# Probabilities instead of values as the stationary operand of the attention's value products

## What was changed

Before, 65 columns of values with the 63 that follow were the stationary operand, and 512 probabilities streamed, one matmul for each key tile. After, each head's 128 x 128 block of probabilities is the stationary operand and 65 value columns stream: four matmuls for each key tile, of which each writes its 65 columns of psO, with queries on partitions. psO is then copied whole (128 x 260, float32) into OT, and VectorE reads OT directly in the normalization. The transposes back, their buffer psN with its semaphores for this use, and the zeroed 64 columns behind the values go.

```diff
                         e = (i * 2 + g) * 65
-                        v = {"sel": VAf, "cmp": VCf, "win": VWj[p], "swa": V2j[p]}[ps.kind][:, e:e + 128]
-                        mm = PE.matmul(psO[ps.idx % 2][:], v, pr[:, h2 * 512:(h2 + 1) * 512], start=(i == 0), stop=(i == ps.n - 1))
+                        v = {"sel": VAf, "cmp": VCf, "win": VWj[p], "swa": V2j[p]}[ps.kind][:, e:e + 65]
+                        for h in range(4):
+                            mm = PE.matmul(psO[ps.idx % 2][:, 65 * h:65 * h + 65], pr[:, h2 * 512 + 128 * h:h2 * 512 + 128 * h + 128], v,
+                                           start=(i == 0 and h == 0), stop=(i == ps.n - 1 and h == 3))
                     mm.then_inc(o_done, 1)
...
-                        if w.kind == "norm":
-                            PE.wait_ge(evacuated, w.ps.idx + 1)
-                            if w.no:
-                                PE.wait_ge(n_free, w.no)
-                            for h in range(4):
-                                mm = PE.transpose(trv[:, h, 0:65], OT[w.ps.idx % NOT][0:65, h * 128:(h + 1) * 128], ident[0:65, 0:65])
-                            mm.then_inc(n_full, 1)
-                        elif w.kind == "band":
+                        if w.kind == "band":
...
-            OT = [sbD(f"OT{i}", [128, 512], BF16) for i in range(NOT)]
+            OT = [sbD(f"OT{i}", [128, 4, 65], F32) for i in range(NOT)]
...
-                def normalize(ps, no):
+                def normalize(ps):
                     kind = {"cmp": 0, "sel": 1, "win": 2, "swa": 3}[ps.kind]
-                    DVE.wait_ge(n_full, no + 1)
+                    o = OT[ps.idx % NOT]
+                    DVE.wait_ge(evacuated, ps.idx + 1)
...
-                        chained(DVE.tensor_scalar(rs4[:], trv[:, :, 64], 1e-30, None, ALU.max))
+                        chained(DVE.tensor_scalar(rs4[:], o[:, :, 64], 1e-30, None, ALU.max))
...
-                        DVE.tensor_tensor(ntmp, trv[:, :, 0:64], fb, ALU.mult).then_inc(n_free, 1)
-                        DVE.wait_ge(n_free, no + 1)
+                        chained(DVE.tensor_tensor(ntmp, o[:, :, 0:64], fb, ALU.mult))
...
-                        if ps.idx >= NOT:
-                            DVE.wait_ge(n_full, plan.norm_of[ps.idx - NOT] + 1)
-                        DVE.tensor_copy(OT[ps.idx % NOT][0:65, :], psO[ps.idx % 2][0:65, :]).then_inc(evacuated, 1)
+                        DVE.tensor_copy(OT[ps.idx % NOT][:].rearrange("p h e -> p (h e)"), psO[ps.idx % 2][:, 0:260]).then_inc(evacuated, 1)
```

More of the change, by code:

```diff
@@ L81, in __init__ @@
                  Work("fin", j=NOWN - 1, half=0), Work("fin", j=NOWN - 1, half=1))
-        self.norm_of, self.band_of, self.trb_of, self.fin_of, self.fcopy_after = {}, {}, {}, {}, {}
+        self.band_of, self.trb_of, self.fin_of, normed = {}, {}, {}, set()
         nn = nm = 0
         for ps in self.passes:
-            assert ps.idx < NOT or ps.idx - NOT in self.norm_of
+            assert ps.idx < NOT or ps.idx - NOT in normed
             for w in [w for ws in ps.then for w in ws]:
-                if w.kind in ("norm", "fin"):
+                if w.kind == "norm":
+                    normed.add(w.ps.idx)
+                elif w.kind == "fin":
                     w.no, nn = nn, nn + 1
-                    if w.kind == "norm":
-                        self.norm_of[w.ps.idx] = w.no
-                    else:
-                        self.fin_of[w.j, w.half] = w.no
+                    self.fin_of[w.j, w.half] = w.no
                 elif w.kind in ("band", "trb"):
@@ L98, in __init__ @@
                         self.trb_of[w.j, w.g] = w.no
-                elif w.kind == "fcopy":
-                    self.fcopy_after[w.j] = nn
     def run(self, kind, j, g, n):
@@ L270, in build @@
         sbP, psP = maker(esP)
-        VAf = sbP("VAf", [128, NCH * 130 + 64], BF16)
-        VA = VAf[:, 0:NCH * 130].rearrange("p (t g e) -> p t g e", g=2, e=65)
+        VAf = sbP("VAf", [128, NCH * 130], BF16)
+        VA = VAf[:].rearrange("p (t g e) -> p t g e", g=2, e=65)
         GS = sbP("GS", [128, 16, 24], F32)
-        VCf = sbP("VCf", [128, 8 * 130 + 64], BF16)
-        VC = VCf[:, 0:8 * 130].rearrange("p (t g e) -> p t g e", g=2, e=65)
+        VCf = sbP("VCf", [128, 8 * 130], BF16)
+        VC = VCf[:].rearrange("p (t g e) -> p t g e", g=2, e=65)
         band = sbP("band", [128, 8, 256], BF16)
@@ L355, in pool @@
                 POOL.dma_start(out=WK[:], in_=w_K.ap()).then_inc(wk_in, 16)
-                POOL.memset(VAf[:, NCH * 130:], 0.0).then_inc(init_done, 1)
                 POOL.memset(VA[:, :, :, 64:65], 1.0).then_inc(init_done, 1)
@@ L361, in pool @@
                 POOL.memset(VCf[:], 0.0).then_inc(init_done, 1)
-                POOL.wait_ge(init_done, 5)
+                POOL.wait_ge(init_done, 4)
                 POOL.memset(VC[:, :, :, 64:65], 1.0).then_inc(init_done, 1)
@@ L815, in stage_d @@
             KWj = [sbD(f"KWj{p}", [128, 2, 640], BF16) for p in range(2)]
-            VWj = [sbD(f"VWj{p}", [128, 5 * 130 + 64], BF16) for p in range(2)]
+            VWj = [sbD(f"VWj{p}", [128, 5 * 130], BF16) for p in range(2)]
             K2j = [sbD(f"K2j{p}", [128, 2, 256], BF16) for p in range(2)]
-            V2j = [sbD(f"V2j{p}", [128, 2 * 130 + 64], BF16) for p in range(2)]
+            V2j = [sbD(f"V2j{p}", [128, 2 * 130], BF16) for p in range(2)]
             atj = [sbD(f"atj{p}", [128, 310], BF16) for p in range(2)]
@@ L835, in stage_d @@
             psN, psM = psD("psN"), psD("psM")
-            trv = psN[:].bitcast(BF16)[:, 0:264].rearrange("p (h e) -> p h e", h=4)
             trf = psN[:].bitcast(BF16).rearrange("p (m c) -> p m c", m=8)
@@ L874, in pool @@
             def pool():
-                for p in range(2):
-                    POOL.memset(VWj[p][:, 650:714], 0.0).then_inc(d_zero, 1)
-                    POOL.memset(V2j[p][:, 260:324], 0.0).then_inc(d_zero, 1)
                 for g in range(2):
@@ L897, in vw_load @@
                 def vw_load(j):
-                    SP.dma_start(out=VWj[j % 2][:, 0:650], in_=vw_d.ap()[:, j].rearrange("p t g e -> p (t g e)")).then_inc(win_in[j % 2], 16)
+                    SP.dma_start(out=VWj[j % 2][:], in_=vw_d.ap()[:, j].rearrange("p t g e -> p (t g e)")).then_inc(win_in[j % 2], 16)
                 def swa_load(j):
@@ L904, in swa_load @@
                                  in_=qs_d.ap().rearrange("(r d) t -> d r t", d=64)[:, :, 128 * j:128 * j + 128]).then_inc(swa_in[p], 16)
-                    SP.dma_start(out=V2j[p][:, 0:260], in_=v2_d.ap()[:, j].rearrange("p t g e -> p (t g e)")).then_inc(swa_in[p], 16)
+                    SP.dma_start(out=V2j[p][:], in_=v2_d.ap()[:, j].rearrange("p t g e -> p (t g e)")).then_inc(swa_in[p], 16)
                 def at_load(j):
@@ L1020, in values @@
                         PE.wait_ge(evacuated, ps.idx - 1)
-                    if pi == 0 and ps.kind == "win" and ps.j == ps.g == 0:
-                        PE.wait_ge(d_zero, 4)
                     PE.wait_ge(exp_done, q + 1)
@@ L1065, in pe @@
                             PE.wait_ge(fcopied, 2 * w.j + w.half + 1)
-                            PE.wait_ge(n_free, w.no)
+                            if w.no:
+                                PE.wait_ge(n_free, w.no)
                             for c4 in range(4):
@@ L1086, in chained @@
                     DVE.wait_ge(step, steps[0])
-                def normalize(ps, no):
+                def normalize(ps):
                     kind = {"cmp": 0, "sel": 1, "win": 2, "swa": 3}[ps.kind]
-                    DVE.wait_ge(n_full, no + 1)
+                    o = OT[ps.idx % NOT]
+                    DVE.wait_ge(evacuated, ps.idx + 1)
                     if kind == 3:
                         DVE.wait_ge(esink_done, 1)
-                        chained(DVE.tensor_tensor(rs4[:], trv[:, :, 64], esink[:, 4 * ps.g:4 * ps.g + 4], ALU.add))
+                        chained(DVE.tensor_tensor(rs4[:], o[:, :, 64], esink[:, 4 * ps.g:4 * ps.g + 4], ALU.add))
                     else:
-                        chained(DVE.tensor_scalar(rs4[:], trv[:, :, 64], 1e-30, None, ALU.max))
+                        chained(DVE.tensor_scalar(rs4[:], o[:, :, 64], 1e-30, None, ALU.max))
                     chained(DVE.reciprocal(fac[:], rs4[:]))
@@ L1104, in normalize @@
                             DVE.wait_ge(fcopied, 2 * (ps.j - 2) + 2)
-                        DVE.tensor_tensor(acc, trv[:, :, 0:64], fb, ALU.mult).then_inc(n_free, 1)
-                        DVE.wait_ge(n_free, no + 1)
-                    else:
-                        DVE.tensor_tensor(ntmp, trv[:, :, 0:64], fb, ALU.mult).then_inc(n_free, 1)
-                        DVE.wait_ge(n_free, no + 1)
+                        chained(DVE.tensor_tensor(acc, o[:, :, 0:64], fb, ALU.mult))
+                    else:
+                        chained(DVE.tensor_tensor(ntmp, o[:, :, 0:64], fb, ALU.mult))
```

(11 more changed lines are left out.)

## What the kernel has to compute

```
sc = einsum('bqgrd,bngd->bgrqn', qc, kc) * scale + bias
p  = exp(sc - m) / sum(exp(sc - m))            # masked; with a sink in the second part
o  = einsum('bgrqn,bngd->bqgrd', p, v)
...
out = gs[..., 0:1] * oc + gs[..., 1:2] * o_s + gs[..., 2:3] * o_w
```

## Baseline

| what | value |
|---|---|
| median of 3 executions | 2753.74 us (2753.06 to 2756.05) |
| profiled execution, span of the slowest core | 2750.2 us |
| spans of the 8 cores | 2725.0 to 2750.2 us |
| mean granted TensorE clock of the cores | 0.981 to 0.984 |
| TensorE matmul busy | 2602.0 us (95%), 16288 matmuls |
| TensorE weight load busy | 1457.1 us (53%) |
| VectorE busy | 948.7 us (34%) |
| ScalarE busy | 1699.7 us (62%) |

### Profiler output for the unedited kernel

One profiled execution on the slowest core, in us unless ns is written; L12 is line 12 of the kernel. 1 busy time (PEld: TensorE's weight loads), 2 busy tenths in 40 slices (PEclk: granted clock), 3 DMA queues, 4 the chain that ended last, 5 costly groups with the idle time before them and its releaser, 6 DMA issues.

```text
span 2750.2 us, 49101 instructions; the slowest of 8 cores (2725.0 to 2750.2 us)
## 1 busy us (share of the span) xinstructions
PE 2602.0 (95%) x16288; PEld 1457.1 (53%) x16288; DVE 948.7 (34%) x2319; ACT 1699.7 (62%) x1892; POOL 87.6 (3%) x183
## 2 busy tenths in 40 slices
PE   7999898977999999999999999999979989999998
PEld 3554454433444444434434343433358868888887
DVE  4766573145543333213223030300014462233222
ACT  4444441135788888898898989899924433333222
POOL 0000000010100000000000000000000000000000
PEclk9999999989999999999999999999989999999999
DMA  8899987845433222202200000000163443011100
GB/s 229 224 239 239 242 222 175 196 73 80 69 57 50 51 49 43 48 15 42 37 9 15 9 15 10 6 5 5 69 226 100 131 138 124 32 40 42 45 16 32
DMA packets 218574, 237.06 MB, mean 86 GB/s; under 512 B 110544, under 2 KB 193616, under 8 KB 209216
## 3 DMA queue, kind: packets, MB, share of 16 engines
q1 hardware_dynamic: 189200, 169.91, 21.9%
q0 software_dynamic: 29056, 63.85, 12.4%
q10 hardware_dynamic: 80, 0.16, 0.0%
HBM read 223.22 MB, written 73.20 MB: 108 GB/s over the span
## 4 chain that ended last, share of the span: by engine, by line
PE 82%; DMA 6%; DVE 5%; SPq 3%; issue 3%; ACT 1%; DVEq 0%; POOL 0%; ACTq 0%; POOLq 0%
PE psS L1010 21%; PE psO L1029 19%; PE pG L1404 5%; PE pZ L1427 4%; PE pU L1427 4%; PE pG L1318 4%; PE psS L1012 3%; DMA xq<-xb 3%; PE pU L1404 3%; PE p_v L599 2%; PE pZ L1343 2%; PE pU L1330 2%; SPq L407 2%; PE p_vcn L570 1%; PE p_st L550 1%
## 5 line engine op out<-in xcount | busy, mean ns | idle before, releaser
L963 ACT ACTIVATE PT<-psS 128x1024 bf16<-128x1024 f32 x1216 | 1169.2, 1012 | 165.5 <-PE psS L1012 139.4
L1010 PE MATMUL psS<-QA,KT 127*128 127x512 bf16 (+1 forms) x2176 | 667.6, 378 | 2.7 <-ACT PT L963 1.6
L1029 PE MATMUL psO<-PT,VAf 128*128 128x512 bf16 x2176 | 648.5, 379 | 7.3 <-DVE OT L1151 6.4
L1151 DVE CAST OT<-psO 65x512 bf16<-65x512 f32 x128 | 87.9, 687 | 809.4 <-PE psO L1029 790.3
L1029 PEld LDWEIGHTS psO<-PT,VAf 128*128 128x128 bf16 x2176 | 211.3, 98 | 270.1 <-issue 16.5
L1010 PEld LDWEIGHTS psS<-QA,KT 127*128 127x128 bf16 (+1 forms) x2176 | 153.3, 96 | 352.7 <-issue 317.8
L498 DVE SCALAR_TENSOR_TENSOR uTw<-xq,gn,rs 128x512 bf16<-128x512 f32 x256 | 172.5, 747 | 131.7 <-ACT rs L463 123.1
L454 ACT ACTIVATE WQ<-xq 128x2048 bf16<-128x2048 f32 x64 | 121.3, 1909 | 118.7 <-DMA xq<-xb 118.6
L1593 DVE TENSOR_TENSOR GH<-yT 128x512 bf16<-128x512 bf16 x128 | 54.2, 424 | 316.4 <-ACT yT L1509 316.4
L1404 PE MATMUL pG<-u,W1m 128*128 128x256 bf16 x1376 | 158.6, 273 | 0.0
L1012 PE MATMUL psS<-uTw,ident 128*128 128x512 bf16 x384 | 148.5, 387 | 0.0
(11 more groups left out here) (221 smaller groups left out, 2882.4 us busy)
## 6 DMA issues: line engine op xcount, KB each, us to landing
xq<-xb SPq DMA_DIRECT2D x64, 1024.0 KB, 11.1
w_d<-w_m POOLq DMA_DIRECT2D x64, 256.0 KB, 4.5
xoE<-xT_own SPq DMA_DIRECT2D x8, 1024.0 KB, 6.3
W1m<-w_d POOLq DMA_DIRECT2D x2, 4096.0 KB, 22.0
ht_d<-xoE SPq DMA_DIRECT2D x8, 1024.0 KB, 5.4
KT<-w_d POOLq DMA_DIRECT2D x2, 4096.0 KB, 13.8
QA<-qn_d SPq DMA_DIRECT2D x88, 64.0 KB, 2.4
xoE<-ht_d SPq DMA_DIRECT2D x5, 1024.0 KB, 5.7
```

The lines of the kernel that those rows point to most:

```text
L963: ACT.activation(probs(ps, pi), psS[q % 2][:, 0:ps.width(pi), :].rearrange("p a c -> p (a c)"), AF.Exp).then_inc(exp_done, 1)
L1010: mm = PE.matmul(psS[q % 2][:, h2, :], lhsT, rhs, start=True, stop=not biased)
L1029: mm = PE.matmul(psO[ps.idx % 2][:], v, pr[:, h2 * 512:(h2 + 1) * 512], start=(i == 0), stop=(i == ps.n - 1))
L1151: DVE.tensor_copy(OT[ps.idx % NOT][0:65, :], psO[ps.idx % 2][0:65, :]).then_inc(evacuated, 1)
```

## On the chip

The kernel now needs 1.4% less time.

| what | before | after |
|---|---|---|
| median | 2754.7 us (4 executions) | 2708.5 us (4 executions, 2706.7 to 2738.6) |
| ratio to before | | 0.986, 95% interval 0.983 to 0.990 |
| profiled execution, span of the slowest core | 2750.2 us | 2707.4 us |
| attention stage, start of the first exp to start of the last, median of the 8 cores | 1429.0 us (1427.7 to 1432.3) | 1382.4 us (1381.3 to 1386.3) |

What follows compares the result with a forecast made beforehand. TensorE and ScalarE were taken to limit the attention stage in turn, ScalarE in unbiased pairs, TensorE in biased ones. Value products 62 us plus transposes 15 us, copy nothing, made 77 us: 2678 us predicted, range 2650 to 2712.

Steps and rivals of the forecast that it cites:

- cheaper value products: Attention passes where TensorE is the limit: 624 tiles, each value product 0.10 us less, together 62 us.
- the transposes: Attention stage: removing the transposes back, 128 groups of 0.12 us, gives 15 us, nearly all where TensorE is the limit.
- the shorter copy: Attention stage: the shorter copy of psO is off the path, so it adds nothing to the 77 us.
- The cost of the new form: Value products: a small matmul takes about 29 ns with its load hidden, so a key tile costs 0.12 us, not 0.216.
- the feared slower outcome: Value products: stationary loads not hidden over long runs, each small matmul 0.1 us, total about 3110 us; slower overall 0.08.
- The lower granted clock: Second way to end slower: lower clock in stretches where TensorE idled a third of the time; no size; slower overall 0.08.
- The 960 unbiased pairs are held by ScalarE: Attention pairs without bias: TensorE needs 0.86 us, the exp about 0.96 us, so TensorE's gain there is worth nothing.
- The 0.96 us: ScalarE in the attention stage: cost of one exp of 1024 columns, taken as 1169.2/1216.
- Nearly all of it should count: Biased pairs: TensorE still costs 1.10 us, above the exp's 0.96, so nearly all of the 77 us becomes time gained.
- the sum of 624 tiles: Tiles counted where TensorE is the limit: 256 at the ends of "sel", 160 "win", 64 "swa", 144 "cmp"; 62 us.

## Looking back

### Why the prediction was right in its direction and wrong in its size

The forecast was 2678 us, 77 us gained: 62 us from cheaper value products in the passes where TensorE was the limit, 15 us from the transposes, nothing from the shorter copy. The time was 2708.5 us, inside the stated range of 2650 to 2712 but at its far end: 46 us less than before by the medians and 38 us by the ratio of 0.986. The attention stage is shorter by 46.6 us.

**Main cause.** The value products became as cheap as forecast, but in the biased pairs (two key tiles, each with a second score matmul for its bias) another limit lies just below the one that was lifted: the round trip of a score buffer between TensorE and ScalarE. With two buffers, an exp of 1.02 us, 0.15 us until the next scores start, 1.03 us for four score and bias matmuls with their latency, and 0.15 us until the next exp make 2.35 us for two pairs, 1.175 us each. TensorE's sum went from 1.30 to 1.11 us; the pair went to 1.175 us. Cutting the value products further, to one head in four, shortened the stage by only 5.6 us and left 2.35 us between exps of one buffer; with a third score buffer, taken from other uses, the pair took TensorE's 1.11 us; that alone shortened the stage by 7.7 us, and the same cut then gave 30.2 us more. A shorter exp in the biased pairs, with TensorE's work as it was, shortened the stage by 10.3 us.

**The cost of the new form: right.** Eight matmuls of 65 columns with a fresh 128 x 128 block each take 0.24 us, where two of 512 columns took 0.43 us. The loads stay hidden over 10176 of them, so the feared slower outcome, with loads in the open, did not come. The Trainium skill, page "TensorE: Matmul & The Clock Gate", section "Weight-path perf modes — Fast Weight Load (FWL) and DoubleRow", says that a fast load is on when the stationary operand has 128 columns and isn't fp32; the trace agrees, with 0.03 us from start to start. The same page's section "LDWEIGHTS (loading the stationary operand)" puts one load at columns / 1.2 ns, which gives an estimate of 107 ns; the records do show 97 ns for each load, but not as distance, since they overlap. What counts is the distance.

**The lower granted clock that was named as a risk: hardly.** From 1250 to 1350 us it was 1.00 before and after, though TensorE's busy time there fell from 98.9 to 90.0 of 100 us; the means of the cores went from 0.981-0.984 to 0.979-0.982. Within the attention stage the time at half clock, the 1.2 GHz level, rose from 34 to 41 us (medians of the 8 cores), all of it in the stage's first 161 us of some 1382.

**"The 960 unbiased pairs are held by ScalarE, and what TensorE gains there is worth nothing": right within a pass, wrong why.** ScalarE alone could go at 0.90 to 0.92 us, as the kernel with three score buffers did. With two, before and after alike, the exps inside a pass are 0.92 and 0.99 us apart in turn: 1.02 + 0.15 + 0.59 + 0.15 = 1.91 us for two pairs, the same loop. In the kernel after:

```profile
992.17 2.94 ACT L955 ACTIVATE PT<-psS 128x1024 bf16<-128x1024 f32 x3
993.34 0.59 PE L1002 MATMUL psS<-QA,KT 127*128 127x512 bf16 x2 [0.17 <-ACT PT L955]
```

The first of these three exps ends at 992.17 + 1.02 = 993.19, the scores into its buffer start at 993.34 and end at 993.93, and the third exp, which reads them, starts at 994.09.

The Trainium skill, page "ScalarE: Activation LUTs", section "What ACT_TABLE_LOAD costs", says that an activation takes 186 ns + 0.833 ns a column with immediate scale and bias and that neighbours overlap by about 93 ns. For 1024 columns that gives an estimate of 1.04 us and of 0.95 us for the distance; the traces have 1.02 and 0.90 to 0.92 us. The 0.96 us that the forecast took as ScalarE's cost is busy time over the number of exps, of which 32 have 512 columns only. It is about the distance that the loop allows (0.92 and 0.99 us in turn), not what ScalarE needs.

**"Nearly all of it should count": this is the step that failed.** It took each value product's saving of 0.10 us as time gained, since a biased pair's work on TensorE stayed above that of an exp; the loop came in between. A biased pair went from 1.30 to 1.175 us, 0.13 us in place of 0.20 us. The gain by stretch, from the distances between the starts of the exps (mean of the 8 cores; the measured column adds to 46.4 us):

| stretch | forecast gain, us | measured gain, us |
|---|---|---|
| biased "sel" pairs, chunks 3 to 15 (208 tiles x 0.10) | 21 | 11.8 |
| "win", chunks 3 to 15 (130 tiles) | 13 | 6.8 |
| "cmp", chunks 3 to 15 (136 tiles) | 14 | 4.5 |
| "swa", chunks 3 to 15 (52 tiles) | 5 | 3.6 |
| chunks 0 to 2, all passes (98 tiles) | 10 | 10.5 |
| unbiased "sel" pairs, chunks 3 to 15 | 0 | 9.2 |
| transposes (in all of the rows above) | 15 | |

Chunks 0 to 2 stand together because waits of 4 to 10 us between two exps, several of them for VectorE, move between their passes: one of 6.9 us before, in the second "sel" pass of chunk 0, is gone, and one of 6.5 us came in the first window pass of chunk 2, which became 7.4 us longer. The first biased pair of a "sel" pass gained nothing in its median in group 1 (1.35 us both times): there a long score phase follows short ones, and the loop, not TensorE's sum, sets the wait. Of the 144 tiles of "cmp" 112 have no bias, so they belonged with the unbiased pairs and not in the sum of 624 tiles: the exps of unbiased pairs inside these passes stayed 0.92 or 0.99 us apart, and 4.1 of the 4.5 us came before the first pair of group 1. Of the 9.2 us of the unbiased "sel" pairs 8.2 came in the first ten pairs of a pass, where the engines have other work between them, and 4.7 of these in the first four pairs of group 0, where a longer copy of psO costs time too.

**The transposes: 15 us forecast, about 2 us measured.** Put back alone, with their waits, they lengthened the stage by 2.1 us. The forecast put them nearly all where TensorE was the limit, but four of the eight groups of a chunk stand in "sel" passes, nearly all among unbiased pairs, where TensorE has about 0.3 us to spare once the value products are cheap. That this room hides them is argued and wasn't tested by itself.

**"The shorter copy of psO is off the path": wrong.** With the copy alone made as long as before (0.69 in place of 0.43 us) the kernel took 2719.5 us, ratio 0.990, and the stage was 16.9 us longer; about 12 us of it for the length as such, by proportion. VectorE was busy for a third of the time, but the copy stands in its order ahead of the reading of the block scores. TensorE waits for that reading before its next band product (the matmuls that make the block scores), and the scores of the "sel" pass that follows stand behind this product: at such a place in chunk 9 an exp waited 1.21 us in place of 0.41 us. So a term that the sum held at nothing made about a quarter to a third of the gain (12 to 17 of 46.6 us), and by difference 46.6 - 2.1 - (12 to 17) leaves 28 to 33 us for the value products in place of 62. That difference takes the three terms as additive; the value form alone, with the old copy and transposes, wasn't run.

What stays open: how much of the shortfall in each kind of pass the loop explains outside the biased "sel" pairs, where alone its distances were read pair by pair; and what a third score buffer gives where it costs no other buffer.

### What to carry to other kernels

Before a gain on a busy engine is counted, work out the next floor as well: for a buffer that two engines pass to and fro it is (work of one + work of the other, each with its latency, + two signals) divided by the number of buffers, and the mean busy time per instruction of the second engine is no substitute. An engine that is idle two thirds of the time can still be on the path through the order of its work; a change that shortens one of its steps is priced from the wait behind it. To test whether work is on the path, cut it further: if the cut gives next to nothing, look for a loop that doesn't contain it, and lengthen or shorten that loop.

### What the runs showed of the hardware

- Small matmuls of 65 streamed columns with a fresh 128 x 128 stationary block each start about 0.03 us apart, in bursts of eight, through a whole stage.
- Between the end of an exp and the start of the matmul that waits for it, and between the recorded end of a matmul and the exp that waits for it, lie 0.15 us each (996.46 to 996.61 and 997.64 to 997.79 in the kernel after); the second comes on top of a matmul's recorded 0.38 us, of which 0.22 us are its place in the row.
- Exps of 1024 columns can follow each other at 0.90 to 0.92 us though one takes 1.02 us: with three score buffers and fewer value products 110 of them filled 100 us.
- Leaving out three quarters of the small matmuls in the kernel with two score buffers shifted the exps from 1.11 and 1.24 us to 1.00 and 1.35 us apart and changed the sum of the two by nothing.
